# The row for keys that do not exist: one f32r matmul per score tile in place of one GpSimd addition to the bias table

### What does this kernel compute?

```python
scores = jnp.einsum('bnqhgd,bnkhd->bnhgqk', q, kb) * (HEAD_DIM ** -0.5)
scores = scores + bias                       # T5 relative bias, one table for all blocks
valid = ((dist >= 0) & (dist < WINDOW)) & ((blk > 0) | (kk >= BLOCK))
scores = jnp.where(valid, scores, -jnp.inf)  # keys before token 0 do not exist
p = jnp.exp(scores - m)                      # m: largest score or sink
```

### Which lines change?

The GpSimd addition goes. `shift_scores` waits for the DMA of the bias table instead. ScalarE makes two one-partition f32r tiles, the key row twice side by side (392 elements) and 69 ones, ahead of issuing the bias load. In `scores`, each of the four banks of a group first gets ones x key row as a matmul with one row of K, and the three score matmuls accumulate onto it. There are two groups, so eight such matmuls.

```diff
+        beyond = sb("beyond", [1, 2 * WIN], F32R)
+        ones_r = sb("ones_r", [1, NQ], F32R)
...
             product_lo(PAIRS - 1)
-            pool.wait_ge(bias_landed, 16)
-            pool.wait_ge(rows_landed, 16)
-            pool.tensor_tensor(bias[0:NQ, :, :], bias[0:NQ, :, :],
-                               rowp[0:NQ, PR_KEYS:PR_KEYS + WIN].unsqueeze(1).broadcast_to([NQ, HEADS, WIN]),
-                               ALU.add).then_inc(bias_ready, 1)
             stats(2, win)
...
             act.wait_ge(gated_lo, GROUPS)
+            act.wait_ge(rows_landed, 16)
+            act.activation(beyond[:].rearrange("p (x n) -> p x n", x=2),
+                           rowp[0:1, PR_KEYS:PR_KEYS + WIN].unsqueeze(1).broadcast_to([1, 2, WIN]), ACT.Copy)\
+                .then_inc(beyond_ready, 1)
+            act.activation(ones_r[:], ones[0:1, 0:NQ], ACT.Copy).then_inc(beyond_ready, 1)
             act.dma_start(bias[0:NQ, :, :],
...
-            dve.wait_ge(bias_ready, 1)
+            dve.wait_ge(bias_landed, 16)
             shift_scores(0, range(4))
...
                 pe.wait_ge(mean_ready, 3)
+                pe.wait_ge(beyond_ready, 2)
+                for i in range(4):
+                    pe.matmul(ps[0:NQ, S_BANKS[c][i], 0:2 * WIN], ones_r[0:1, :], beyond[0:1, :], start=True, stop=False)
...
                     m = mm3_moved(ps[0:NQ, S_BANKS[c][i], 0:2 * WIN], qt_h[:, c, tile], qt_l[:, c, tile],
-                                  keys_h, keys_l, True, True)
+                                  keys_h, keys_l, False, True)
```

More of the change, by code:

```diff
@@ L317, in build @@
         prod_lo = sem("prod_lo")
-        bias_ready = sem("bias_ready")
+        beyond_ready = sem("beyond_ready")
         kv_zeroed = sem("kv_zeroed")
```

### Where does the old version spend its time?

One profiled execution on the slowest core, in us unless ns is written; L12 is line 12 of the kernel. 1 busy time (PEld: TensorE's weight loads), 2 busy tenths in 40 slices (PEclk: granted clock), 3 DMA queues, 4 the chain that ended last, 5 costly groups with the idle time before them and its releaser, 6 DMA issues. The chain is left out here.

```text
span 514.0 us, 7985 instructions; the slowest of 8 cores (512.4 to 514.0 us)
## 1 busy us (share of the span) xinstructions
PE 463.7 (90%) x2788; PEld 392.8 (76%) x2788; DVE 417.1 (81%) x671; ACT 324.9 (63%) x569; POOL 222.4 (43%) x219
## 2 busy tenths in 40 slices
PE   2999998998899999999999949999739899999995
PEld 1899988887899999999999949986427455455563
DVE  3765548999767799999999985687886986888983
ACT  4566666565535678877777613455664786777861
POOL 5500006888622204546456751123300045777790
PEclk9899999999899999999999969999857999999998
DMA  7995885988289997777676644777314899999990
GB/s 187 270 240 163 219 229 148 209 205 223 87 232 332 279 280 240 227 228 213 208 213 210 231 137 152 216 231 212 120 42 125 244 271 325 332 325 309 328 317 25
DMA packets 37387, 112.90 MB, mean 220 GB/s; under 512 B 3993, under 2 KB 11593, under 8 KB 37347
## 3 DMA queue, kind: packets, MB, share of 16 engines
q1 hardware_dynamic: 30384, 106.53, 68.0%
q10 hardware_dynamic: 6835, 5.80, 5.8%
q0 software_dynamic: 128, 0.05, 0.1%
HBM read 110.92 MB, written 1.45 MB: 219 GB/s over the span
## 5 line engine op out<-in xcount | busy, mean ns | idle before, releaser
L845 DVE TENSOR_TENSOR w_l<-raw_a,w_h 128x1024 fp32r<-128x1024 f32 x129 | 158.0, 1242 | 27.5 <-ACT w_h L585 27.4
L585 ACT ACTIVATE w_h<-raw_a 128x1024 fp32r<-128x1024 f32 x129 | 132.8, 1050 | 19.7 <-DMA raw_a<-stream 12.7
L1260 PE MATMUL ps<-hn_s,w_h 128*128 128x392 f32 x480 | 142.6, 366 | 0.3
L1261 PE MATMUL ps<-hn_s,w_l 128*128 128x196 f32 x480 | 121.1, 252 | 0.0
L1260 PE MATMUL ps<-act_s,w_h 128*128 128x392 f32 x304 | 93.5, 377 | 7.2 <-DVE h L888 6.5
L1261 PEld LDWEIGHTS ps<-hn_s,w_l 128*128 128x128 f32 x480 | 91.7, 191 | 0.0
L1260 PEld LDWEIGHTS ps<-hn_s,w_h 128*128 128x128 f32 x480 | 90.2, 188 | 1.5 <-issue 1.1
L845 DVE TENSOR_TENSOR w_l<-raw_b,w_h 128x1024 fp32r<-128x1024 f32 x60 | 79.9, 1356 | 13.8 <-ACT w_h L585 13.8
L1261 PE MATMUL ps<-act_s,w_l 128*128 128x196 f32 x304 | 78.6, 259 | 0.0
L1260 PEld LDWEIGHTS ps<-act_s,w_h 128*128 128x128 f32 x304 | 59.5, 196 | 8.3 <-DVE h L888 6.7
L585 ACT ACTIVATE w_h<-raw_b 128x1024 fp32r<-128x1024 f32 x60 | 61.0, 1047 | 4.4 <-PE ps L1331 3.3
(11 more groups left out here) (185 smaller groups left out, 854.8 us busy)
## 6 DMA issues: line engine op xcount, KB each, us to landing
raw_a<-stream SPq DMA_DIRECT2D x136, 512.0 KB, 6.4
raw_b<-stream SPq DMA_DIRECT2D x64, 512.0 KB, 6.6
ring_w<-ws_t ACTq DMA_DIRECT2D x16, 132.0 KB, 4.6
ring_b<-b_s ACTq DMA_DIRECT2D x16, 98.0 KB, 5.3
rel_lines<-line_sb ACTq DMA_DIRECT2D x1, 1138.5 KB, 17.3
h<-x_t SPq DMA_DIRECT2D x8, 130.0 KB, 7.7
bias<-rel_lines ACTq DMA_DIRECT2D x1, 845.2 KB
out<-h SPq DMA_DIRECT2D x2, 138.0 KB
```

What stands on the lines that cost most here:

```text
L585: act.activation(halves(c)[0], raw(c), ACT.Copy).then_inc(hi_split, 1)
L845: dve.tensor_tensor(halves(c)[1], raw(c), halves(c)[0].bitcast(F32), ALU.subtract)\
L1260: pe.matmul(both, stat_h, mov, start=start, stop=False)
L1261: return pe.matmul(both[:, 0], stat_l, mov_h, start=False, stop=stop)
```

### How fast was the old version?

| | |
|---|---|
| median of 3 executions | 516.79 us (516.45 to 517.35) |
| profiled execution, its own time | 515.78 us |
| its span (slowest core) | 514.0 us; all cores 512.4 to 514.0 us |
| PE busy | 463.7 us (90%) |
| DVE busy | 417.1 us (81%) |
| ACT busy | 324.9 us (63%) |
| POOL busy | 222.4 us (43%) |
| mean granted TensorE clock | 0.951 to 0.964 of full, by core |

### What happened to the run time?

Faster: a run takes 1.5% less time than it did.

| | before | after |
|---|---|---|
| median | 516.62 us (516.31 to 517.35, 4 runs) | 508.85 us (508.21 to 510.29, 4 runs) |
| ratio to before | | 0.9853, 95% interval 0.9838 to 0.9868 |
| profiled execution, its own time | 515.78 us | 508.98 us |
| spans of the cores | 512.4 to 514.0 us | 504.5 to 507.2 us |
| last convolution step of the first MLP on VectorE to first shift of the scores, median of 8 cores | 77.7 us | 68.7 us |

The last three rows are differences of start times on each core (the very last runs to the end of the core's span), medians of the 8 cores. They leave out the time ahead of the last convolution step, which differs from core to core (in the profile after, this step starts between 286.7 and 289.2 us), and with it the two ScalarE copies near 172 us, which are read further down.

The account below looks back on a forecast made before the run. All work behind TensorE's stop, to the end of the down projection, was taken to follow TensorE: 516.8 - 6.5 - 2.0 + 1.3 = 509.6, a little less for other subtractions, so 509.5 us, range 507.5 to 512.0.

Parts of the forecast that it names:

- GpSimd and VectorE hold each other up: At GpSimd's large addition from 292.60 (7.84 us): VectorE's subtraction from 293.65 takes 7.87 us against about 1.24 for its like.
- The stop of 6.5 us comes off the end: TensorE's 6.46 us standstill until 303.38, waiting for VectorE's additions to h, should go: -6.5 us at the end.
- The half clock after the stop costs 2.0 us: TensorE from 303.4 to 308: 4.6 us at 9/16 of the rate, about 2.0 us lost, should come off.
- Four matmuls of the second group cost 1.3 us, the first group none: Scores: second group's one-row matmuls ahead of VectorE's shift, 4 x 0.32 = +1.3 us; first group's vanish in a wait.
- The ScalarE copies near 172 us cost nothing in the likeliest case: Two small added ScalarE copies, where TensorE has splits in store: 0 to 0.5 us, likeliest none.
- A little less for other subtractions beside GpSimd: VectorE's other subtractions running beside GpSimd: a little off the sum, from 509.6 to 509.5 us.
- The way to a slower kernel: Long subtraction has another cause, or the stop moves to the next reader; both groups' matmuls remain: 518.8 us; slower 0.03.

### Why was the prediction right?

The forecast was 509.5 us, with 507.5 to 512.0 as its range; measured were 508.85 us. The main cause of the gain: a single large GpSimd instruction, the addition of the key row to the whole bias table, kept one VectorE subtraction waiting until it was over; behind this subtraction stood VectorE's additions to `h`, which free TensorE's banks, so TensorE stopped for 6.46 us and came back at half its clock (0.50). Without the addition the stop is 0.27 us, and the stage around it takes 68.7 us in place of 77.7.

- **"GpSimd and VectorE hold each other up": shown.** The step was read from two rows: an addition of 7.84 us and, 1.05 us into it, a subtraction that took 7.87 us where its like take 1.24. With the same addition cut into sixteen instructions at the same place and nothing else changed, the two subtractions took 3.17 us, not 9.01, and the kernel came to 0.9852 of the time before, as the change itself did (0.9853). With one addition over half of the heads the subtraction took 4.57 us. It is the length of one instruction that counts, not the work. The Trainium skill says the same ("SBUF — State Buffer", Who interferes with whom): a VectorE instruction with two SBUF inputs contends with a GpSimd instruction that reads SBUF, and the later one blocks until the earlier is over. By that rule an instruction that only writes should not block, and the trace of the kernel before agrees. These are GpSimd's memsets and a VectorE subtraction beside them, which takes its usual 1.22 us:

```profile
346.72 0.75 POOL L531 MEMSET k_h<- 128x784 f32 x1
347.42 0.75 POOL L531 MEMSET k_l<- 128x784 f32 x1
```

```profile
346.88 1.22 DVE L845 TENSOR_TENSOR w_l<-raw_a,w_h 128x1024 fp32r<-128x1024 f32 x1
```

- **"The stop of 6.5 us comes off the end": right.** It went from 6.46 to 0.27 us, 6.2 us, and no later wait took it up: from the last shift of the scores to the end it is 138.0 us, 137.6 before, while the cores differ by 1.1 us before and 1.6 after.
- **"The half clock after the stop costs 2.0 us": right in kind, too small.** The sum counted from the restart at 303.4 to 308 us, where the rows read ended. The clock of the kernel before stayed at 0.50 in the next window too, and rose within the one after it:

```profile
308.00:309.00 1.00, 1.00 (x6) 1.00 (x5) 0.07 (x1) 1.00 (x2) 0.92 (x2) 0.50 0.80 250
309.00:310.00 1.00, 1.00 (x6) 1.00 (x6) 0.79 (x1) 0.18 (x1) 0.12 (x1) 0.58 0.52 209
```

  A mean of 0.58 in the last microsecond puts the rise at 309.8, so 6.5 us at 9 matmuls for 16 are 2.8 us, 0.8 more than the sum had. With the stop that makes 6.2 + 2.8 = 9.0 us, which is what the stage lost (77.7 to 68.7). In the kernel before, the half clock lasted 5.9 to 6.5 us behind the restart on six of the cores, and 5.5 and 3.1 us on the other two, where the stage was shorter, 77.4 and 76.3 us.
- **"Four matmuls of the second group cost 1.3 us, the first group none": right.** With four times as many in the second group the kernel took 512.85 us, 4.0 us more for twelve matmuls. With all eight left out the kernel took 508.34 us, and the stage ahead of the first shift stayed at 68.7 us, so the first group is free. The second group's four took 1.33 us on the slowest core and 0.82 to 1.47 us over all, less where the clock was still full for some of them.
- **"The ScalarE copies near 172 us cost nothing in the likeliest case": too low by 0.3 us, though inside the 0 to 0.5 us allowed.** From VectorE's last addition to `h` before the copies to its next read of the mean it took 4.41 to 4.45 us on every core of the kernel before, and the same with the addition in sixteen pieces or over half of the heads, where the copies are absent too. In the kernel after it took 4.68 to 4.69 us, and the same without its eight matmuls or with four times as many in the second group, where the copies stay. VectorE's next subtraction waits 1.02 us for ScalarE there, 0.80 before. The rows of the slowest core before and after:

```profile
171.94 0.36 DVE L888 TENSOR_TENSOR h<-ps,h 128x196 f32<-128x196 f32 x1
176.39 0.15 DVE L862 TENSOR_SCALAR mean<-ps 128x2 f32<-128x2 f32 x1
```

```profile
173.16 0.36 DVE L890 TENSOR_TENSOR h<-ps,h 128x196 f32<-128x196 f32 x1
177.84 0.15 DVE L864 TENSOR_SCALAR mean<-ps 128x2 f32<-128x2 f32 x1
```

  From the same addition to the last convolution step it is 115.5 us before and 115.9 after (medians of the cores), so the delay is not made up.
- **"A little less for other subtractions beside GpSimd" (0.1 us): no run shows it.** The two subtractions ahead of the long one, of which the second ran beside the start of the addition, took 2.80 us together before and 2.79 after.

The predicted sum had -8.5, +1.3 and -0.1, the measured one has -9.0, +1.3 and +0.3: 516.6 - 9.0 + 1.3 + 0.3 = 509.2 us, and 508.85 was measured, within the 0.8 us of its interval. That the forecast of 509.5 us came so near is in part luck: the half clock, 0.8 us too small, was nearly made up by a stop 0.3 us too large and copies put at nothing that cost 0.3 us. The way to a slower kernel, that the long subtraction had another cause, did not come about: the sixteen pieces rule it out.

### What carries over to other kernels?

Look in the timeline for a VectorE instruction several times as long as its like, and for a GpSimd instruction that began before it and ends about one normal duration before it: that is a wait which no list of waits names, as the engine counts as busy. The remedy need not be to take the work away; cutting the GpSimd instruction into sixteen pieces (0.6 us each where VectorE is not in the way) brought the same measured time here, without one more matmul. When a stop of TensorE is priced, follow the granted clock until it is back at 1.00, and place what is added where the engine behind it is waiting for something else: four matmuls were free ahead of the first shift of the scores and cost their full 1.3 us ahead of the second. Small copies on an engine that feeds the others are not free either: two of them cost 0.3 us.

### What did the runs show of the hardware that was not expected?

- A GpSimd instruction's span seems to hold its own wait for VectorE: the addition over 16 heads took 7.84 us and that over 8 heads 4.53, so a head is 0.41 us and the rest 1.2 us, about what was left (1.1 us) of the VectorE subtraction under way at its start.
- With the addition in sixteen short pieces the two engines take turns: a piece beside one of VectorE's subtractions took 1.6 us, one with none beside it 0.6 (0.55 to 0.57 us from start to start), and the first thirteen took 12.55 us in place of some 7.3. The first three subtractions took 1.6 to 1.7 us each in place of 1.2. GpSimd had the time, so this cost the stage only 0.3 us.
- With the addition over half of the heads, the stretch at the half clock after a stop of the same length (3.13 and 3.16 us) was 6.1 us on one core and 3.2 us on another of the same execution.
- A matmul of one row of K is hardly cheaper than a full one: 0.31 us from start to start for 392 columns at the half clock (12 of them 3.7 us), where the score matmuls with 128 rows take 0.32 to 0.33 us.
